# Two-layer hybrid decoder trunk: gate product and eight convolution taps placed between the sixth and the seventh key gather on GpSimd

## Chip, cores and metric

The kernel runs on one core of one Trainium2 chip. The metric is the device time of one execution in microseconds; of several runs the median counts.

## What is computed

Two consecutive decoder layers are run for one prompt of 256 tokens and for 8 samples of one token each. Each layer normalizes its input, projects it once and splits the result among four groups: a convolution group, an attention group with forget gates, a gated linear attention and a retention. Then come an output projection and a feed-forward part (a dense SwiGLU in layer 0, a top-2-of-8 expert SwiGLU in layer 1). The change concerns the first two groups:

```python
u = c_a * jax.nn.sigmoid(c_g)
y, conv_new = causal_dwconv(u, conv_buf, lw['conv_w'], lw['conv_b'])       # width 31, per channel
out_a = jax.nn.silu(layer_norm(y, lw['conv_ln_g'], lw['conv_ln_b']))
...
# a sample's attention: its new query against 2048 past keys, gathered by page_table
s_past = (jnp.einsum('bqhd,bkhd->bhqk', q, k_past) * scale + (gn[..., :, None] - gp[..., None, :]))
p = jax.nn.softmax(jnp.concatenate([s_past, s_new], axis=-1), axis=-1)
```

u has 256 channels, held as two tiles of 128 partitions.

## The kernel before, in words

Every engine has a program of its own, written out in order, and they meet on semaphores. Activations lie feature-major: 128 partitions hold features, the free axis holds 264 tokens (256 of the prompt, 8 of the samples). Z holds the 28 tiles of the input projection.

**The ring.** Six slots of 2 MB hold, in one fixed order of "units", the weights and the gathered pages (`ring_units`, L197). For a layer this order is: input projection units in0, in1, in2, then key 0, in3, key 1, in4, key 2, in5, key 3, in6, key 4, in7, key 5, key 6, key 7, then the modulation weights ada4 to ada11, the value gathers v0 to v7, in layer 0 the first four modulation units of layer 1, and out0, out1. A unit may be loaded once the unit six places before it has been used (`wait_slot_free`, L504). So key 5 waits for key 2's use, key 6 for the use of in5 by TensorE's projection, key 7 for key 3, ada4 for in6, ada5 for key 4, ada6 for in7, ada7 for key 5, ada8 for key 6 and ada9 for key 7. SP issues the weight loads (L600) in this order. GpSimd issues the gathers (L709) in this order, since only an indirect DMA can follow the page table.

**GpSimd's queue** (L648 to L716) is, for each layer: two loads of the conv state (UB, L699), gathers of keys 0, 1, 2, then eight small gathers of forget values (L686) and two loads of recurrent states (SG and SR in the tile ST, L715, L716), gathers of keys 3 to 7, then `glu` and `taps`, then the eight value gathers. `glu` (L655) waits for ScalarE's sigmoid of the gate and for the four state loads (states_in), and multiplies a by the gate, for the samples (L661) and for the prompt (L662, into UP). `taps` (L666) does the prompt's convolution, 31 taps. Tap 0 is one product into y (L673); each later tap is a product into O (L673) and a sum into y (L675). Each instruction works on 128x512 elements and is waited for before the next. At the end a memset (L677) signals conv_taps.

**VectorE** computes a sample's key scores from the gathered keys: `key_scores(b)` is one product of 128x4096 in place (L1735) and one reduction (L1736), which frees the slot. Keys 0 and 1 are done between other steps, keys 2 to 7 one after the other. Then follow fifteen small chained sums (L1779, the suffix sums of forget values), the row terms (L1787 to L1790), the prompt's attention rows (L1793 to L1801), and the samples' softmax (L1805 to L1824), which asks TensorE for five small products in between. Only then does it wait for conv_taps and finish the convolution (L1833 to L1849), upon which the gated linear attention begins.

**TensorE** does all input projections (L764), the prompt's score products (L929 to L932), then waits for each head's probabilities before it transposes them (L769) and multiplies by values (L947, L948). Between these steps it does "fill", a set number of background steps of the modulation rows (L819) and later of the value products (L827), in a fixed order: the table FILL says how many steps each place has in layer 0 and layer 1. In layer 0 they are 16 steps at 's', one at each 'pt', 4 at 'snew', 8 at 'suf', 8 at 'sumb' and 8 at 'mean'; a modulation unit has 8 steps. Layer 1 has 16 at 's', one at each 'pt', none at 'snew', 1 at 'suf', 6 at 'mxt'.

**ScalarE** copies finished banks to SBUF, computes exponentials and stores results.

Of the kernel before, what the change touches and what calls it, by code (L numbers as in the profile page):

```python
# [32 lines left out]
NS = 8  # L33
# [4 lines left out]
KW = 31  # L38
# [137 lines left out]
for _l in range(L):  # L176
    ROWS_OF.append([('ada', _l, i) for i in range(ADA1, NADA)])
    ROWS_OF[_l] += [('pv', _l, i) for i in range(NS // 2)]
    if _l + 1 < L:
        ROWS_OF[_l] += [('ada', _l + 1, i) for i in range(ADA1)]  # L180

FILL = {'s': (16, 16), 'pt': (1, 1), 'snew': (4, 0), 'suf': (8, 1), 'mxt': (0, 6), 'mxb': (0, 0),
        'sumb': (8, 0), 'mean': (8, 0), 'var': (0, 0), 'gate': (4, 0), 'lag': (14, 8), 'kq': (8, 8),
        'gk': (8, 16), 'gx': (5, 8), 'gs': (4, 0), 'gn': (8, 9), 'rr': (0, 16),
# [77 lines left out]
def trunk_kernel(nc, xT, cT, vt, consts, conv_in, gla_in, ret_in, ptr, cache_k, cache_v, cache_logf,  # L262
# [3 lines left out]
    with ctx:  # L266
# [50 lines left out]
        def v_(l, name, i=0, n=1):  # L317
            return VT[:, l, VCOL[name] + i:VCOL[name] + i + n]
# [82 lines left out]
        def small(a, n=1, rows=P):  # L401
            return SM[0:rows, a:a + n]
# [70 lines left out]
        def unit(u):  # L473
            return slot((UPOS[u] + SHIFT) % NSLOT)

        def unit_full(u):

            n, pages = UPOS[u], u[0] in 'kv'
            count = sum((v[0] in 'kv') == pages for v in UNITS[n % NSLOT:n + 1:NSLOT])
            return (pages_full if pages else slot_full)[n % NSLOT], 16 * count  # L480
# [23 lines left out]
        def wait_slot_free(eng, u):  # L504
            n = UPOS[u]
            if n >= NSLOT:
                wait_unit_used(eng, UNITS[n - NSLOT])
            if NEXT <= n < NEXT + NSLOT:

                if (n + SHIFT) % NSLOT < NLOW:  # L510
                    eng.wait_ge(flow_ready, max(q for q in range(NFP) if q % NRAW // 2 == (n + SHIFT) % NSLOT) + 1)
                else:
                    eng.wait_ge(fpiece_used, NFP)
# [134 lines left out]
        @block.gpsimd  # L648
        def _(pool):
            chain = Chain(pool, pool_chain)  # L650
            pool.dma_start(IDXI[:, :], ptr).then_inc(page_idx, 16)
            chain(nc.gpsimd.memset(UP[:, :, 0:KW - 1], 0.0))
            G = nc.gpsimd

            def glu(l):  # L655

                ca = Z[:, ZT['ca']:ZT['ca'] + 2, :]
                cg = Z[:, ZT['cg']:ZT['cg'] + 2, :]
                pool.wait_ge(ev["glu_gate"], l + 1)
                pool.wait_ge(states_in, 64 * (l + 1))  # L660
                chain.add(G.tensor_tensor(UB[:, :, :, KW - 1], ca[:, :, NP:T], cg[:, :, NP:T], ALU.mult))  # L661
                G.tensor_tensor(UP[:, :, KW - 1:], ca[:, :, 0:NP], cg[:, :, 0:NP], ALU.mult).then_inc(ev["glu"], 1)  # L662
                chain.wait()
                pool.wait_ge(ev["glu"], l + 1)

            def taps(l, first, last):  # L666

                y = Z[:, ZT['ca']:ZT['ca'] + 2, 0:NP]
                cw = v_(l, 'conv_w', 0, 2 * KW).rearrange("p (c k) -> p c k", c=2)
                t = O[:, :, 0:NP]  # L670
                for k in range(first, last):
                    w = cw[:, :, k:k + 1].to_broadcast([P, 2, NP])
                    chain(G.tensor_tensor(y if k == 0 else t, UP[:, :, k:k + NP], w, ALU.mult))  # L673
                    if k:
                        chain(G.tensor_tensor(y, y, t, ALU.add))  # L675
                if last == KW:
                    G.memset(small(249), 0.0).then_inc(ev["conv_taps"], 1)  # L677
                    pool.wait_ge(ev["conv_taps"], l + 1)

            pool.wait_ge(idx_ready, L)  # L680

            def gather_logf(l):

                pool.wait_ge(ev["fox_qk"], l + 1)
                for b in range(NS):
                    nc.gpsimd.indirect_dma_start(  # L686
                        scr[:, 3072 + b * TPP * NH:3072 + (b + 1) * TPP * NH], None,
                        cache_logf.rearrange("n l (s t) h -> (n l s) (t h)", t=TPP),
                        bass.IndirectOffsetOnAxis(ap=IDX[:, l, b:b + 1], axis=0)).then_inc(logf_in, 16)

            for l in range(L):
                if l:

                    pool.wait_ge(ev["cat"], l)
                    pool.wait_ge(stored, 16 * STORES_PER_LAYER * l)
                    pool.wait_ge(ev["dense_out"], 1)
                    chain(G.memset(UP[:, :, 0:KW - 1], 0.0))
                for c in range(2):
                    pool.dma_start(UB[:, c, :, 0:KW - 1], conv_in[l, :, c]).then_inc(states_in, 16)  # L699
                for kind, cache in (('k', cache_k), ('v', cache_v)):  # L700
                    rows = cache.rearrange("n l (s t) h d -> (n l s) (t h d)", t=TPP)
                    for b in range(NS):
                        u = (kind, l, b)

                        if (kind, b) == ('v', 0):
                            glu(l)
                            taps(l, 0, KW)
                        wait_slot_free(pool, u)
                        nc.gpsimd.indirect_dma_start(  # L709
                            unit(u), None, rows,  # L710
                            bass.IndirectOffsetOnAxis(ap=IDX[:, l, b:b + 1], axis=0)
                        ).then_inc(unit_full(u)[0], 16)
                        if (kind, b) == ('k', 2):
                            gather_logf(l)
                            pool.dma_start(SG, gla_in[l]).then_inc(states_in, 16)  # L715
                            pool.dma_start(SR, ret_in[l]).then_inc(states_in, 16)  # L716

        @block.tensor
        def _(pe):
# [133 lines left out]
            def background(jobs, count):  # L856

                for _ in range(count):
                    if emitted['job'] >= RPOS[jobs[-1]] + 1:
                        return  # L860
                    job, step = ROWJOBS[emitted['job']], emitted['step']
                    row_product(job, step)

                    if step == row_steps(job) // 2 - 1 and job != jobs[0]:
                        turn_rows(ROWJOBS[emitted['job'] - 1])
                    emitted['step'] += 1
                    if emitted['step'] == row_steps(job):
                        emitted['job'] += 1
                        emitted['step'] = 0
# [6 lines left out]
            for l in range(L):  # L876
                def fill(place):
                    background(ROWS_OF[l], FILL[place][l])

# [229 lines left out]
                if l % 2 == 0:  # L1109
# [7 lines left out]
                    for q, (kind, j, i) in enumerate(FSTREAM):  # L1117
                        wh, wl = dense_piece(q)
                        if kind != 'w2':
                            for t in range(2):  # L1120
                                n = 2 * PAIRS.index(('w1', j, i)) + t
                                if n >= 2:

                                    pe.wait_ge(silu_ready if kind == 'w1' else act_made, n - 1)
                                for c in range(KC):
                                    if q == 0 and t == 0:
                                        pe.wait_ge(hl_ready, c + 1)
                                    cols = slice(t * P, (t + 1) * P)
                                    ins = three(psum[t + 2 * (kind == 'w3')][:, 0:T], wh[:, c, cols], wl[:, c, cols],
                                                HH[:, c, :], HL[:, c, :], c == 0, c == KC - 1)  # L1130
                        else:
                            nk = FB[j][1] // P
                            pe.wait_ge(act_low, sum(w // P for _, w in FB[:j + 1]))
                            for mm_ in range(16 // nk if nk == 4 else KC):
                                m = 4 * i + mm_
                                if KC * j + m >= 4:
                                    pe.wait_ge(y_added, KC * j + m - 3)
                                for k in range(nk):
                                    cols = slice(mm_ * P, (mm_ + 1) * P)
                                    ins = three(psum[4 + m % 4][:, 0:T], wh[:, k, cols], wl[:, k, cols],  # L1140
                                                FAH[:, j % 2, k, :], FAL[:, j % 2, k, :], k == 0, k == nk - 1)
                                if mm_ < (4 if nk == 4 else KC) - 1:
                                    ins.then_inc(y_done, 1)
                        ins.then_inc(fpiece_used, 1)
# [1106 lines left out]
```

## Time and profile before

| | |
|---|---|
| median of 3 runs | 2071.99 us (2071.35 to 2073.03) |
| profiled execution: time, span | 2068.02 us, 2065.8 us |
| TensorE busy | 1894.0 us (92% of the span) |
| VectorE busy | 1454.2 us (70%) |
| ScalarE busy | 1035.7 us (50%) |
| GpSimd busy | 241.6 us (12%) |
| mean granted TensorE clock | 0.92 of full speed |
| GpSimd, between 145 and 236 us | 85.7 us busy of 91 |
| GpSimd, between 728 and 818 us | 85.1 us busy of 90 |

The span is the time from the first to the last record of the profiled execution; its own time has a little around it. Layer 0's part up to the output projection ends near 411 us, its dense part near 623, layer 1's mixing part near 992, and the rest is the experts. Times in rows are microseconds from the span's start. A timeline row reads: start, duration, engine, line, operation, written tile <- read tiles, shapes, count, and in brackets how long the engine had been idle and what ended the idle time. Engines: PE is TensorE, DVE VectorE, ACT ScalarE, POOL GpSimd, SP the queue of weight loads.

### The profile page before, as it was taken

The numbers are of one execution on the slowest core, as the hardware profiler recorded it, in microseconds if no ns is written. First come the engines' busy times: TensorE is split into PE (matmuls) and PEld (weight loads), VectorE is DVE, ScalarE is ACT, GpSimd is POOL, SyncE is SP. The second block draws the span as 40 slices with busy tenths as digits, with TensorE's granted clock in tenths as the row PEclk, the third lists the DMA queues.
The fourth block names the chain that finished last, engine by engine and source line by source line (L and its number), as shares of the span: only waits on it lengthen the run. The fifth ranks groups of instructions, "written<-read, shape, count | busy, mean of one in ns | idle before, by whom it ended". The sixth has DMA issues, their size and how long they took to land.

```text
span 2065.8 us, 27461 instructions
## 1 busy us (share of the span) xinstructions
PE 1894.0 (92%) x9772; PEld 1477.8 (72%) x9772; DVE 1454.2 (70%) x1712; ACT 1035.7 (50%) x1383; POOL 241.6 (12%) x191
## 2 busy tenths in 40 slices
PE   5998798889998994787799999999999999999998
PEld 2775354789996871446588887878878788887886
DVE  1679353445555794543588898988988889798987
ACT  1121322234332202420277777777777777777775
POOL 0159600000000398000000000000000000000000
PEclk7996697899999986887699999999999999999999
DMA  9489383355507693561199899998989989899893
GB/s 362 147 339 333 160 314 133 110 183 176 172 21 255 269 351 129 204 236 53 41 328 360 321 363 336 354 359 318 366 316 371 362 317 364 320 363 360 325 362 138
DMA packets 238516, 552.21 MB, mean 267 GB/s; under 512 B 14792, under 2 KB 43632, under 8 KB 234096
## 3 DMA queue, kind: packets, MB, share of 16 engines
q1 hardware_dynamic: 224736, 475.96, 64.1%
q0 software_dynamic: 5920, 70.23, 8.6%
q10 hardware_dynamic: 7792, 5.08, 0.8%
q8 instruction: 46, 0.75, 0.1%
q14 instruction: 22, 0.18, 0.0%
HBM read 546.16 MB, written 5.08 MB: 267 GB/s over the span
## 4 chain that ended last, share of the span: by engine, by line
PE 75%; POOL 10%; DVE 7%; issue 4%; ACT 2%; DMA 1%; SPq 0%; DVEq 0%; ACTq 0%; POOLq 0%
PE bank L801 18%; PE bank L803 18%; PE bank L802 18%; POOL Z L675 5%; POOL O L673 3%; PE bank L1105 3%; PE bank L769 2%; PE bank L764 2%; PE bank L1183 2%; PE bank L827 2%; PE bank L819 2%; POOL ring_high L686 2%; PE bank L1004 1%; PE bank L1285 1%; DMA ring_low<-w_ada 1%
## 5 line engine op out<-in xcount | busy, mean ns | idle before, releaser
L1674 DVE TENSOR_TENSOR WL<-ring_low,WH 128x1024 fp32r<-128x1024 f32 (+1 forms) x705 | 853.1, 1268 | 159.5 <-ACT WH L1373 81.3
L1576 ACT ACTIVATE WH<-ring_low 128x1024 fp32r<-128x1024 f32 x672 | 676.9, 1062 | 101.1 <-PE bank L803 99.3
L801 PE MATMUL bank<-WH,HGH 128*128 128x512 f32 x896 | 361.3, 403 | 4.3 <-DVE WL L1674 4.3
L803 PE MATMUL bank<-WH,HGL 128*128 128x512 f32 x896 | 350.6, 391 | 0.0
L802 PE MATMUL bank<-WL,HGH 128*128 128x512 f32 x896 | 350.1, 391 | 0.0
L801 PEld LDWEIGHTS bank<-WH,HGH 128*128 128x128 f32 x896 | 168.9, 189 | 41.8 <-DVE WL L1674 4.7
L803 PEld LDWEIGHTS bank<-WH,HGL 128*128 128x128 f32 x896 | 168.7, 188 | 36.3
L802 PEld LDWEIGHTS bank<-WL,HGH 128*128 128x128 f32 x896 | 169.0, 189 | 33.4
L801 PE MATMUL bank<-WH,ATH 128*128 128x512 f32 x448 | 175.8, 392 | 0.0
L803 PE MATMUL bank<-WH,ATL 128*128 128x512 f32 x448 | 174.5, 390 | 0.0
L802 PE MATMUL bank<-WL,ATH 128*128 128x512 f32 x448 | 174.3, 389 | 0.0
L764 PE MATMUL bank<-H,ring_low 128*128 128x264 f32 (+2 forms) x576 | 133.3, 393 | 6.5 <-DVE H L1668 5.7
L764 PEld LDWEIGHTS bank<-H,ring_low 128*128 128x128 f32 (+2 forms) x576 | 107.0, 187 | 31.1 <-issue 9.7
L1373 ACT ACTIVATE WH<-ring_low 128x2048 fp32r<-128x2048 f32 x33 | 63.1, 1917 | 109.6 <-PE bank L803 109.6
L1363 ACT ACTIVATE Z<-bank 128x264 f32<-128x264 f32 (+2 forms) x56 | 21.8, 390 | 184.6 <-PE bank L764 184.6
L801 PE MATMUL bank<-HH,WH 128*128 128x264 f32 x352 | 101.0, 287 | 9.1 <-DVE HL L1674 9.1
L1581 ACT ACTIVATE ATH<-bank 128x512 fp32r<-128x512 f32 x56 | 33.5, 598 | 139.1 <-PE bank L769 139.1
L802 PE MATMUL bank<-HL,WH 128*128 128x264 f32 x352 | 100.7, 286 | 0.0
L803 PE MATMUL bank<-HH,WL 128*128 128x264 f32 x352 | 100.6, 286 | 0.0
L803 PEld LDWEIGHTS bank<-WH,ATL 128*128 128x128 f32 x448 | 84.1, 188 | 17.7
L802 PEld LDWEIGHTS bank<-WL,ATH 128*128 128x128 f32 x448 | 84.2, 188 | 17.0
L801 PEld LDWEIGHTS bank<-WH,ATH 128*128 128x128 f32 x448 | 84.1, 188 | 16.9
(368 smaller groups left out, 2718.3 us busy)
## 6 DMA issues: line engine op xcount, KB each, us to landing
ring_low<-moe_w SPq DMA_DIRECT2D x336, 1024.0 KB, 6.8
ring_low<-ffn_w SPq DMA_DIRECT2D x33, 1024.0 KB, 5.3
ring_low<-w_ada SPq DMA_DIRECT2D x16, 2048.0 KB, 13.8
ring_high<-w_ada SPq DMA_DIRECT2D x8, 2048.0 KB, 16.1
ring_low<-w_in SPq DMA_DIRECT2D x7, 2048.0 KB, 25.9
ring_low<-w_out SPq DMA_DIRECT2D x4, 2048.0 KB, 11.1
ring_high<-w_in SPq DMA_DIRECT2D x3, 2048.0 KB, 10.0
C<-consts SPq DMA_DIRECT2D x1, 1170.0 KB, 18.5
```

What stands on the lines that cost most here:

```text
L673: chain(G.tensor_tensor(y if k == 0 else t, UP[:, :, k:k + NP], w, ALU.mult))
L675: chain(G.tensor_tensor(y, y, t, ALU.add))
L686: nc.gpsimd.indirect_dma_start(scr[:, 3072 + b * TPP * NH:3072 + (b + 1) * TPP * NH], None, cache_logf.rearrange("n l (s t) h -> (n l s) ( ...
L764: ins = mm(psum[pos % 2][0:m, 0:T], w[:, c, col:col + m], H[:, c, :], start=(c == 0), stop=(c == KC - 1))
L769: return nc.tensor.transpose(out, src, ident[0:rows, 0:rows])
L801: mm(out, sh, mh, start=start, stop=False)
L802: mm(out, sh, ml, start=False, stop=False)
L803: return mm(out, sl, mh, start=False, stop=stop)
L1105: ins = mm(psum[m % 2][:, 0:T], w[:, c, (m % 4) * P:(m % 4 + 1) * P], CAT[:, c, :], start=(c == 0), stop=(c == KC - 1))
L1373: A(WH[:, q % NSPLIT, :], raw[q % NRAW], ACT.Copy).then_inc(fhigh_ready, 1)
L1576: A(WH2[:, n % (2 * NSPLIT), :], eraw[q % NRAW][:, n % 2 * HALF:(n % 2 + 1) * HALF], ACT.Copy).then_inc(high_ready, 1)
L1674: return tt_(out, full, high.bitcast(F32), ALU.subtract)
```

## The change

glu and the first eight taps (taps 0 to 7) are issued behind the gather of key 5 (b = NS - 3) and ahead of the gathers of keys 6 and 7; the other 23 taps follow behind the gather of key 7 and ahead of the value gathers. The instructions are the same, and so are their waits.

```diff
+TAPS_EARLY = 8
...
                     for b in range(NS):
                         u = (kind, l, b)
 
-                        if (kind, b) == ('v', 0):
-                            glu(l)
-                            taps(l, 0, KW)
                         wait_slot_free(pool, u)
                         nc.gpsimd.indirect_dma_start(
...
                             pool.dma_start(SG, gla_in[l]).then_inc(states_in, 16)
                             pool.dma_start(SR, ret_in[l]).then_inc(states_in, 16)
-
-
+                        if (kind, b) == ('k', NS - 3):
+                            glu(l)
+                            taps(l, 0, TAPS_EARLY)
+                        if (kind, b) == ('k', NS - 1):
+                            taps(l, TAPS_EARLY, KW)
```

## Rows read from the trace of the kernel before

**Rows 1.** The page's chain that ended last, by engine, then by line.
```profile
PE bank L801 18%; PE bank L803 18%; PE bank L802 18%; POOL Z L675 5%; POOL O L673 3%; PE bank L1105 3%; PE bank L769 2%; PE bank L764 2%; PE bank L1183 2%; PE bank L827 2%; PE bank L819 2%; POOL ring_high L686 2%; PE bank L1004 1%; PE bank L1285 1%; DMA ring_low<-w_ada 1%
```

**Rows 2.** Timeline of GpSimd, layer 0, state load to second tap.
```profile
117.24 0.61 POOL L716 DMA_DIRECT2D ST<-ret_in  x1
...
143.00 0.94 POOL L709 DMA_INDIRECT ring_high<-cache_k,IDX  x1 [21.33 <-PE bank L764]
...
145.27 0.24 POOL L661 TENSOR_TENSOR UB<-Z 128x16 f32<-128x16 f32 x1
...
146.89 5.33 POOL L673 TENSOR_TENSOR Z<-UP,VT 128x512 f32<-128x512 f32 x1
152.29 1.04 POOL L673 TENSOR_TENSOR O<-UP,VT 128x512 f32<-128x512 f32 x1
153.41 1.27 POOL L675 TENSOR_TENSOR Z<-Z,O 128x512 f32<-128x512 f32 x1
```

**Rows 3.** Timeline of VectorE, layer 0, end of the softmax and later.
```profile
233.00 1.42 DVE L1824 TENSOR_TENSOR PR<-PR,SM 128x512 f32<-128x512 f32 x1
235.83 0.74 DVE L1833 TENSOR_TENSOR ring_high<-UB,VT 128x248 f32<-128x248 f32 x2 [1.41 <-POOL SM L677]
...
296.46 0.69 DVE L1902 TENSOR_TENSOR Z<-Z 128x512 f32<-128x512 f32 x1
```

**Rows 4.** Timeline of VectorE, layer 1: key 6, end of the softmax, wait.
```profile
738.18 4.42 DVE L1735 TENSOR_TENSOR ring_low<-ring_low,ring_high 128x4096 f32<-128x4096 f32 x1
...
807.87 1.58 DVE L1824 TENSOR_TENSOR PR<-PR,SM 128x512 f32<-128x512 f32 x1
818.24 0.74 DVE L1833 TENSOR_TENSOR ring_high<-UB,VT 128x248 f32<-128x248 f32 x2 [8.79 <-POOL SM L677]
```

**Rows 5.** DMA issues, us to landing: issued at 117.24, 143.00, 632.39, 633.71.
```profile
ST<-ret_in POOLq DMA_DIRECT2D x1, 512.0 KB, 5.6
...
ring_high<-cache_k,IDX POOLq DMA_INDIRECT x1, 8.7
...
ring_low<-cache_k,IDX POOLq DMA_INDIRECT x1, 10.9
...
ring_low<-cache_k,IDX POOLq DMA_INDIRECT x1, 16.8
```

**Rows 6.** Timeline of VectorE, layer 0: products of keys 3, 5, 6, 7; suffix sums.
```profile
129.32 4.43 DVE L1735 TENSOR_TENSOR ring_high<-ring_high 128x4096 f32<-128x4096 f32 x1 [11.51 <-DMA ring_high<-cache_k,IDX]
...
146.90 4.42 DVE L1735 TENSOR_TENSOR ring_low<-ring_low,ring_high 128x4096 f32<-128x4096 f32 x1
...
155.69 4.41 DVE L1735 TENSOR_TENSOR ring_high<-ring_high 128x4096 f32<-128x4096 f32 x1
...
164.47 4.63 DVE L1735 TENSOR_TENSOR ring_high<-ring_high 128x4096 f32<-128x4096 f32 x1
...
173.77 17.33 DVE L1779 TENSOR_TENSOR ring_high<-ring_high 128x32 f32<-128x32 f32 x15
```

**Rows 7.** Timeline of SP, layer 0: the loads of ada4 to ada7.
```profile
158.03 9.15 SPq L600 DMA_DIRECT2D ring_low<-w_ada  x4
```

**Rows 8.** Timeline of TensorE: first transposes of layers 0 and 1; a fill between.
```profile
200.26 0.90 PE L769 MATMUL bank<-C,ring_high 128*128 128x128 f32 x3 [3.09 <-DVE ring_high L1801]
...
216.33 1.05 PE L819 MATMUL bank<-ring_low,CT 128*9 128x512 f32 x8
...
782.75 0.90 PE L769 MATMUL bank<-C,ring_high 128*128 128x128 f32 x3 [6.38 <-DVE ring_high L1801]
```

**Rows 9.** Timeline of GpSimd, layer 1: second state load, gather of key 6.
```profile
699.86 0.60 POOL L716 DMA_DIRECT2D ST<-ret_in  x1
...
725.64 0.94 POOL L709 DMA_INDIRECT ring_low<-cache_k,IDX  x1 [21.37 <-PE bank L764]
```

**Rows 10.** Windows: length, busy us of PE, PEld, DVE, ACT, POOL, then PEclk, DMA share, GB/s.
```profile
200.26:217.31 17.05, 14.11 (x51) 5.57 (x51) 5.46 (x10) 4.39 (x14) 16.03 (x14) 0.69 0.31 113
782.75:796.63 13.88, 10.94 (x43) 4.82 (x43) 5.46 (x10) 4.02 (x13) 13.07 (x11) 0.82 0.28 104
```

## The prediction

> **What bounds the kernel now.** I read the page's chain of waits first [rows 1]. Expert products fill most of it, but two lines of one GpSimd loop, L675 and L673, hold 5% and 3%, about 165 us of a span of 2065.8, and the change moves nothing else. The timeline of GpSimd shows where [rows 2]: in layer 0 the queue stands 21.33 us before the seventh key gather (143.00), and only behind the eighth come gate product and 31 taps. The timeline of VectorE shows who wants them [rows 3]: its last softmax operation starts at 233.00 and takes 1.42, then it waits 1.41 us for the taps. In layer 1 it waits 8.79 us [rows 4]. These two waits, 10.2 us together, are all that earlier taps can give by themselves. Behind them lies a second chain, nearly as long in layer 0: key gather, key scores, suffix sums, softmax, on VectorE, ScalarE and TensorE. It begins at the gathers that the change puts behind the taps. I number samples from 0, as the code does: key 6 is the seventh.
>
> **Where the taps may start.** glu waits for the two state loads. The second is issued at 117.24 and lands 5.6 us later [rows 2, 5], at 122.8; GpSimd is through with key 5 at 121.7 (143.00 less 21.33). From glu's first instruction to the first tap it is 1.62 us (145.27 to 146.89), so the taps start at 124.5.
>
> **What eight taps take.** Undisturbed, a product takes 1.04 us and a sum 1.27, with 0.08 between (152.29, 153.41). Eight taps are 8 products and 7 sums: 8 x 1.12 + 7 x 1.35 = 18.4 us. Alone they would end at 142.9, just when the gather is released. They are not alone. The first product took 5.33 us from 146.89, and VectorE's key product of 128x4096 ran from 146.90 for 4.42 [rows 2, 6]: GpSimd's instruction ended 0.90 after it. The other way round, the key product at 164.47 took 4.63 instead of 4.42. One waits until the other's instruction is over. The Trainium skill, "SBUF — State Buffer", section "SBUF: two separate sides", calls this an exclusive lock on a shared port pair, held for a whole instruction by a GpSimd one or by a VectorE one with two SBUF inputs, and the trace agrees (5.33 for 1.04); by that rule the sum is mine, without any lock it would be that of the first rival.
>
> Key products 3, 4 and 5 (the first at 129.32, then one each 8.8 us) now fall onto the moved taps. Laid end to end, M a product and A a sum: M0, M1, A1 and M2 run to 129.2 and A2 to 130.5; key product 3 lasts to 134.8 and holds M3, done at 135.7; A3, M4 and A4 reach 139.5; key product 4 holds M5 to 144.7; A5, M6 and A6 reach 148.5; key product 5 holds M7 to 153.7; A7 ends at 155.0. The gather of key 6 is issued at 155.4, that of key 7 at 156.6 (0.94 of instruction and 0.3 of issue each). That is 12.4 us later than 143.00, with 23 taps left.
>
> **What the late gather does.** Through its own waits for GpSimd, VectorE ends keys 3 to 5 some 1.5 us later, at 157.2. Before, key 6 was in time: issued at 143.00, landed 8.7 us on at 151.7, and VectorE started it at 155.69 [rows 5, 6]. From 155.4 it takes at least 8.7 again. SP sends four w_ada loads from 158.03 [rows 7], when before the gathers had landed; a gather beside weight loads took 10.9, one behind such a gather 16.8 [rows 5]. I take 9.8, the middle of 8.7 and 10.9, since it has the engines to itself for its first 2.6 us: it lands at 165.2, 9.5 later than 155.69. Key 7, at 156.6 + 16.8 = 173.4, is there before VectorE wants it at 174.0. So the suffix sums start 9.5 later than 173.77.
>
> Nothing up to the softmax takes this back. The fifteen suffix operations still run beside taps, as before. TensorE stood 3.09 us before it could transpose the first probabilities [rows 8], so it had no work to win time with. The w_ada loads that wait for keys 6 and 7 go out some 10 us later; the program wants them in the fills 'sumb' and 'mean', behind the softmax's own products, so I cost that at nothing, and if it weren't hidden, it would be a wait of TensorE at L819. The wait for the taps goes: 23 taps of 2.47 from 157.8, with two more holds of 4.1, end near 223, 20 us ahead of their need. And with GpSimd silent by then, the softmax's last product, 1.42 us, should take 0.69 like another of 128x512 at 296.46 [rows 3]: 0.7 back. **Layer 0: 9.5 - 1.4 - 0.7 = +7.4 us.**
>
> Layer 1 has the same pattern, 582.6 us later: state load at 699.86, gather of key 6 at 725.64 [rows 9], which the same laying out puts at 738.1 (+12.5). With 9.8 to land it is 747.9, against key 6's start at 738.18 [rows 4]: +9.7. TensorE stood 6.38 us there [rows 8], so again all of it passes. The wait for the taps was 8.8, and the last product goes from 1.58 to 0.69. **Layer 1: 9.7 - 8.8 - 0.9 = 0.0 us.**
>
> After this stage come dependent steps; weight loads go out as slots fall free, so both differences pass to the end. No instruction is added; the stores of the conv state wait for glu, and get it earlier than they did, which is worth nothing, since ScalarE reaches them after all projections. The sum is +7.4. On the profiled execution's own 2068.0 this gives 2075.4; that execution stood 4.0 below the runs' median of 2071.99, so for a median I say **2079.4 us**. A difference under 0.2%, 4.1 us, can't be told from none.
>
> **Rivals.**
> - *The taps fit the gap.* If the holds did not fall on the moved taps, they would end at 142.9, the gathers would go out on time, and only the two waits for taps would change: -1.4 - 8.8, or 2061.8. It is decided at key products 3 to 5. For it, 142.9 against 143.00 is a perfect fit; against it, the instruction of GpSimd that met such a product lasted it out. Chance 0.10.
> - *The same way, but small.* Key 6 lands in 8.7 in both layers (-2.2), and TensorE's clock helps: from the first transpose to the row-term product layer 0 took 17.05 us at a granted 0.69 of 2.4 GHz (it changed between 1.2 and 2.4 on the way), layer 1 13.88 at 0.82 [rows 10]. Less the eight fill products (1.05, at 216.33 [rows 8]) that only layer 0 has there, it loses 2.1 by the slower clock. A longer stand before may bring the clock of layer 1, which rose sooner after the longer of the two stands. That is -4.3: 2075.1, not to be told from none. Both must come: 0.17, and 0.03 for other ways to end level.
> - *The loads get in front.* If w_ada shares the engines with the gather from its start, 16.8 holds for key 6 too, +7 in each layer: 2093.4. But SP's loads start 2.6 us behind it. Chance 0.10.
> - *Gains that no row prices.* Many small operations of VectorE are longer beside taps, and fewer lie beside them. Over 4 us below none: 0.04.
>
> **How the numbers follow.** The forecast has the remaining 0.56. Slower by over 0.2% are the forecast and the late gather, 0.66; within 0.2% are 0.20; faster 0.14. The forecast's own bounds come from the landing, 8.7 to 10.9 in two layers: 2077.2 to 2081.6. To hold 8 in 10, the range takes in the small rival's 2075.1 and 8 us below it for gains that no row prices, and reaches upward over half-way to the late gather: 2067 to 2088. Outside lie the first rival, 0.10, and most of the late gather.
>
> **What would show it.** Right: tap instructions from 124.5, three of them over 5 us long before the gather; key 6 issued near 155 and 738; VectorE standing some 8 us before key 6 in both layers; taps done near 223 and 806 and no wait of L1833 for GpSimd; TensorE standing near 12 and 16 us before L769. Wrong: key 6 issued near 143 or started before 160; a wait of L1833 for GpSimd; a stretch from the first probabilities to L1833 that is 4 us shorter or more, which would make the late gather good.

## The result, and the profile after

| | before | changed |
|---|---|---|
| median, us | 2071.35 (2065.88 to 2073.09, 7 runs) | 2083.91 (2081.48 to 2095.36, 7 runs) |
| ratio | | 1.0075, 95% interval 1.0052 to 1.0098 |
| profiled execution: its time, span | 2068.02, 2065.8 | 2083.03, 2080.9 |

The change makes the kernel slower, by 0.5% to 1% in these runs. In later runs the ratio was 1.0041 (1.0002 to 1.0080, 10 runs, median 2082.71 beside 2073.89), so the loss is some 9 to 13 us by the medians, and its size is not known more closely than that. The prediction was slower, 2079.4, 2067 to 2088.

In the changed kernel's rows a tap product is L674, a tap sum L676, the key gather L707; from the fills on, each line is one higher than before. The page after, its first part and its chain by engine, then by line:

```profile
PE 1905.3 (92%) x9772; PEld 1482.6 (71%) x9772; DVE 1454.3 (70%) x1712; ACT 1036.0 (50%) x1383; POOL 256.3 (12%) x191
...
PE 76%; DVE 11%; POOL 5%; DMA 3%; issue 3%; ACT 2%; SPq 0%; DVEq 0%; ACTq 0%; POOLq 0%
PE bank L802 18%; PE bank L804 17%; PE bank L803 17%; PE bank L1106 3%; PE bank L770 3%; PE bank L820 3%; PE bank L765 2%; PE bank L1184 2%; DVE ring_high L1780 2%; PE bank L1005 2%; PE bank L828 2%; POOL ring_high L687 2%; POOL Z L676 1%; POOL O L674 1%; PE bank L1286 1%
```

The taps' two lines fell from 8% of the chain to 2%, as the change wants; the suffix sums (L1780) came onto it with 2%, which they had not held [rows 1]. The chain that was second is now the one that ends last. GpSimd, layer 0, from the first operation that needs the states to the gather of key 6:

```profile
124.37 0.22 POOL L662 TENSOR_TENSOR UB<-Z 128x16 f32<-128x16 f32 x1 [1.11 <-DMA ST<-ret_in]
...
132.01 5.10 POOL L674 TENSOR_TENSOR O<-UP,VT 128x512 f32<-128x512 f32 x1
...
141.01 5.10 POOL L674 TENSOR_TENSOR O<-UP,VT 128x512 f32<-128x512 f32 x1
...
150.02 5.10 POOL L674 TENSOR_TENSOR O<-UP,VT 128x512 f32<-128x512 f32 x1
...
156.74 0.96 POOL L707 DMA_INDIRECT ring_high<-cache_k,IDX  x1 [0.27 <-POOL Z L676]
```

Three tap products last 5.10 instead of 1.04, and the gather goes out at 156.74, where [rows 2] had 143.00. In layer 1 it is three tap sums that are held, 5.33 us each instead of 1.27, and the gather goes out at 750.01. VectorE, layers 0 and 1: the products of keys 3 and 6, the suffix sums, the softmax's last product and the conv's first.

```profile
130.73 5.49 DVE L1736 TENSOR_TENSOR ring_high<-ring_high 128x4096 f32<-128x4096 f32 x1 [11.31 <-DMA ring_high<-cache_k,IDX]
...
165.89 4.70 DVE L1736 TENSOR_TENSOR ring_high<-ring_high 128x4096 f32<-128x4096 f32 x1 [7.21 <-DMA ring_high<-cache_k,IDX]
...
184.24 17.34 DVE L1780 TENSOR_TENSOR ring_high<-ring_high 128x32 f32<-128x32 f32 x15
...
240.33 0.69 DVE L1825 TENSOR_TENSOR PR<-PR,SM 128x512 f32<-128x512 f32 x1
241.05 0.74 DVE L1834 TENSOR_TENSOR ring_high<-UB,VT 128x248 f32<-128x248 f32 x2
...
758.78 5.08 DVE L1736 TENSOR_TENSOR ring_low<-ring_low,ring_high 128x4096 f32<-128x4096 f32 x1 [8.18 <-DMA ring_low<-cache_k,IDX]
...
829.12 0.74 DVE L1834 TENSOR_TENSOR ring_high<-UB,VT 128x248 f32<-128x248 f32 x2
```

There is the new wait, 7.21 and 8.18 us, for the gather; the conv waits for no taps any more, yet starts at 241.05 and 829.12, where it had started at 235.83 and 818.24 after its waits [rows 3, 4]. TensorE shows the same delay, and, further on, something that no step of the prediction had:

```profile
210.49 0.90 PE L770 MATMUL bank<-C,ring_high 128*128 128x128 f32 x3 [11.55 <-DVE ring_high L1802]
...
263.05 3.09 PE L1005 MATMUL bank<-Z 64*128 64x128 f32 x16 [5.22 <-DVE Z L1861]
...
275.93 3.09 PE L1005 MATMUL bank<-ring_high 64*128 64x128 f32 x16
```

The same two batches of pair products of the linear attention in the kernel before:

```profile
257.29 3.09 PE L1004 MATMUL bank<-Z 64*128 64x128 f32 x16 [5.22 <-DVE Z L1860]
...
267.24 1.71 PE L1004 MATMUL bank<-ring_high 64*128 64x128 f32 x16
```

The second batch took 1.71 us before and 3.09 after. The windows (columns as in rows 10) say why. Before:

```profile
259.00:262.00 3.00, 3.00 (x17) 1.21 (x15) 2.41 (x6) 1.49 (x5) 0.00 (x0) 0.50 0.03 11
262.00:265.00 3.00, 2.28 (x24) 1.20 (x24) 0.48 (x1) 0.60 (x2) 0.93 (x1) 0.99 0.37 76
```

After:

```profile
278.00:281.00 3.00, 3.00 (x30) 1.46 (x30) 1.47 (x2) 0.00 (x0) 0.00 (x0) 0.57 1.00 423
281.00:284.00 3.00, 3.00 (x32) 2.51 (x26) 0.00 (x0) 1.35 (x6) 0.00 (x0) 1.00 0.27 109
```

TensorE came back from 1.2 to 2.4 GHz some 5 us after the first batch began in the kernel before (262 less 257.29), and over 17 us after it in the changed one (the mean of 0.57 over 278 to 281 puts the rise near 280.6; less 263.05). From the start of this stage on VectorE to its last operation, the level stage from here on, it was 36.7 us before and 41.8 after.

So the shift of 5.2 us at the conv (235.83 to 241.05) had grown to 10.8 by the end of the level stage.

### The profile page after: what moved, and what is told of

It reads as the page before. It is cut to its first block, busy times and chain, and to the rows that moved or that the text cites. A ratio compares the mean times of both kernels' runs of the same rounds, so it can differ in the third digit from the quotient of the medians.

```text
span 2080.9 us, 27463 instructions
## 1 busy us (share of the span) xinstructions
PE 1905.3 (92%) x9772; PEld 1482.6 (71%) x9772; DVE 1454.3 (70%) x1712; ACT 1036.0 (50%) x1383; POOL 256.3 (12%) x191
## 4 chain that ended last, share of the span: by engine, by line
PE 76%; DVE 11%; POOL 5%; DMA 3%; issue 3%; ACT 2%; SPq 0%; DVEq 0%; ACTq 0%; POOLq 0%
PE bank L802 18%; PE bank L804 17%; PE bank L803 17%; PE bank L1106 3%; PE bank L770 3%; PE bank L820 3%; PE bank L765 2%; PE bank L1184 2%; DVE ring_high L1780 2%; PE bank L1005 2%; PE bank L828 2%; POOL ring_high L687 2%; POOL Z L676 1%; POOL O L674 1%; PE bank L1286 1%
```

## The experiments

The readings to decide between. **Theory:** GpSimd's tap products wait out VectorE's key products, so the gather of key 6 goes out late, and the late gather is the cost. **Rivals:** the taps are only longer, and what the kernel pays is their own time; the gather is late but what is lost comes of something behind it. The experiments ran on three chips, each with runs of the kernel before beside them on the same chip, and each is compared with the median of those: 2073.89 (23 runs) for the second runs of both kernels and for five and twelve taps early; 2070.27 (29) for the products left out, the seven taps left out, and five taps with the suffix sums moved; 2072.25 (23) for the rest.

**Both kernels again**, for the spread.

> The kernel before, unchanged, for a second profile. Question: the stretch of the gated linear attention's levels, from VectorE's memset of the score tile (L1861) to its difference for the chunk keys (L1899), took 36.7 us in the first profile of the kernel before in layer 0 (257.5 to 294.2) and 42.1 us in layer 1 (838.2 to 880.3); in the changed kernel 41.8 and 46.9. The instructions are the same; TensorE's granted clock rose earlier in the first. Theory A (the clock's rise falls by chance from execution to execution): this profile shows other lengths than the first one in at least one layer, by 2 us or more. Theory B (the change sets it): 36.7 and 42.1 again, within 0.5.

> The changed kernel, unchanged, for a second profile. Key gather 6 at 155 to 157 and 749 to 751 again, and no wait of VectorE's L1834 for GpSimd. For the stretch of the levels (L1862 to L1900 here) Theory A: other lengths than 41.8 and 46.9 in at least one layer, by 2 us or more, and so a time that is nearer to 2079 in some executions. Theory B: 41.8 and 46.9 again.

The kernel before took 2069.03 and its span was 2066.8. The changed kernel's median was 2082.71 (2073.99 to 2104.24, 10 runs), its span 2080.8. The kernel before ran from 2067.89 to 2090.28 on this chip: single runs of both kernels overlap, and only medians and intervals tell them apart. The level stage took 36.6 and 42.2 us in the second profile of the kernel before, as in the first; in that of the changed kernel it took 41.6 us in layer 0, as in the first, and 42.4 in layer 1 for 46.9, so theory B holds in layer 0 and theory A in layer 1. The gathers of key 6 went out at 158.51 and 753.43, later than expected. Up to layer 0's conv this profile differs from the first in where the states landed and what followed from it. GpSimd:

```profile
126.02 0.22 POOL L662 TENSOR_TENSOR UB<-Z 128x16 f32<-128x16 f32 x1 [4.63 <-DMA ST<-ret_in]
...
158.51 0.97 POOL L707 DMA_INDIRECT ring_high<-cache_k,IDX  x1 [0.27 <-POOL Z L676]
```

VectorE:

```profile
170.08 4.70 DVE L1736 TENSOR_TENSOR ring_high<-ring_high 128x4096 f32<-128x4096 f32 x1 [12.10 <-DMA ring_high<-cache_k,IDX]
```

And SP:

```profile
155.07 8.87 SPq L601 DMA_DIRECT2D ring_low<-w_ada  x4
```

The states landed late, so the taps began 3.1 us behind the 124.5 of the prediction, and the gather of key 6 now found SP's loads issued 3.4 us before it, not behind it. It took 11.6 us to VectorE's start (158.51 to 170.08), and VectorE waited 12.10. Both moved: counted from the first key product, the gather was 3.6 us later than in the first profile, and SP's loads 2.8 us earlier. In the first profile of the changed kernel SP's loads came 2.9 us after the gather:

```profile
159.68 17.09 SPq L601 DMA_DIRECT2D ring_low<-w_ada  x4
```

**Five taps early instead of eight.**

```diff
-TAPS_EARLY = 8
+TAPS_EARLY = 5
```

> Only five taps go ahead of key gather 6, not eight. My theory (two of VectorE's key products hold GpSimd for 4 us each, and the late gather is what costs): five taps with two holds end near 140 to 142, before the gather's release at 143; so the gather goes at 143 to 144.5 as before, key 6 starts within 1.5 us of where it did, both waits for the taps are gone, and the time is 8 to 10 us below the kernel before: 2062. Rival (what costs is the clock of TensorE that follows from VectorE no longer waiting for the taps, not the gather): slower than before by 5 to 10 us, as the changed kernel, since here too VectorE does not wait.

2069.31 median (2056.86 to 2082.20, 12 runs), ratio to the kernel before 0.9969 (0.9938 to 1.0001). GpSimd, layer 0:

```profile
130.55 5.10 POOL L674 TENSOR_TENSOR O<-UP,VT 128x512 f32<-128x512 f32 x1
...
138.21 1.27 POOL L676 TENSOR_TENSOR Z<-Z,O 128x512 f32<-128x512 f32 x1
143.64 0.97 POOL L707 DMA_INDIRECT ring_high<-cache_k,IDX  x1 [4.16 <-PE bank L765]
```

One tap product is held instead of three, the five taps are done at 139.5, and the gather waits for its slot as before and goes out at 143.64. This is 13.4 us below the changed kernel on the same chip, for three taps fewer ahead of the gather. The conv has no wait and starts at 231.94 and 815.08, 3.9 and 3.2 before the kernel before. The time is 7 us above the 2062 that I expected, and its interval still just includes no gain. Of the 3.9 us nothing is left at the first key product of layer 1, which starts 3.6 us later than in the first profile of the kernel before (665.65 for 662.04): 3.3 us go to layer 0's level stage with what leads up to it and 4.2 to the stretch behind it. Within layer 1 the conv then starts 6.8 us earlier.

**Twelve taps early.**

```diff
-TAPS_EARLY = 8
+TAPS_EARLY = 12
```

> Twelve taps go ahead of key gather 6, four more than in the change. My theory (the gather's delay passes in full through key scores and softmax): four taps of 2.47 without another hold, so key gather 6 is 9.9 us later than in the changed kernel in each layer (near 167 and 760), VectorE stands about 17 us before key 6, and the time is 20 us above the changed kernel: 2104, 1.5 to 1.7% above the kernel before. Rival (the slack behind the gather is larger than I think, and the changed kernel's loss comes from elsewhere): within 5 us of the changed kernel.

2105.68 median (2103.10 to 2114.63, 4 runs), ratio 1.0145 (1.0094 to 1.0196): 23.0 above the changed kernel. The gather goes out at 165.88 in layer 0 and TensorE stands 23.71 us before the first transpose:

```profile
222.13 0.90 PE L770 MATMUL bank<-C,ring_high 128*128 128x128 f32 x3 [23.71 <-DVE ring_high L1802]
```

Five, eight and twelve taps hold the same work in all; only its place differs.

**The three key products left out of the changed kernel.**

```diff
-                    d(tt_(k3, k3, bmid(QB[:, b, :], TPP), ALU.mult))
+                    if b not in (3, 4, 5):
+                        d(tt_(k3, k3, bmid(QB[:, b, :], TPP), ALU.mult))
```

> The changed kernel, in which VectorE leaves out the key products of keys 3, 4 and 5 (L1736 for these three; their reductions stay), so that the scores of these keys are no scores. Only GpSimd's times are asked for. My theory (a GpSimd operation and a two-operand VectorE product exclude each other): none of the first 15 tap instructions takes over 2 us, the eight taps need 18.4 us and key gather 6 goes within 1 us of its release by TensorE, near 143 to 145 and 726 to 728, where it was 156.7 and 750.0. Rival (something else makes every sixth instruction or so long, such as loading code): three instructions over 5 us stay, and the gather is as late as before.

2063.73 (one run), span 2061.9. GpSimd, layer 0:

```profile
127.62 0.22 POOL L662 TENSOR_TENSOR UB<-Z 128x16 f32<-128x16 f32 x1 [4.50 <-DMA ST<-ret_in]
...
129.21 1.04 POOL L674 TENSOR_TENSOR Z<-UP,VT 128x512 f32<-128x512 f32 x1
...
145.16 1.04 POOL L674 TENSOR_TENSOR O<-UP,VT 128x512 f32<-128x512 f32 x1
146.27 1.27 POOL L676 TENSOR_TENSOR Z<-Z,O 128x512 f32<-128x512 f32 x1
147.82 0.97 POOL L707 DMA_INDIRECT ring_high<-cache_k,IDX  x1 [0.27 <-POOL Z L676]
```

No tap product is longer than 1.05 ahead of the gather, and two of those behind it, which meet the products of keys 6 and 7, take 5.10 and 5.11. The eight taps take 18.3 us (129.21 to 147.54), beside the 18.4 of the prediction's sum for undisturbed ones. The gather is still 4.8 us behind [rows 2], because the state load landed late in this execution and the taps began at 129.2 instead of 124.5. So the holds are the key products' doing and nothing else's. That a GpSimd instruction that reads SBUF and a VectorE one with two SBUF inputs exclude each other for whole instructions is what the Trainium skill, "SBUF — State Buffer", section "SBUF: two separate sides", says of this pair; the 5.10 with the products and the 1.04 without them agree.

**The kernel before without the prompt's last seven taps, and the same with the gather of key 6 held back.** The second has a wait for the scores of the first six keys ahead of the gather, and nothing else.

```diff
-                for k in range(first, last):
+                for k in range(first, min(last, KW - 7)):
...
+                        if (kind, b) == ('k', NS - 2):
+                            pool.wait_ge(k_used, l * NS + NS - 2)
```

> The kernel before, with the prompt's last seven taps left out of the computation; glu and taps stay where they were. Taps end 17.3 us earlier (7 x 2.47), the gathers are untouched. My theory: what earlier taps can give by themselves are the two waits of VectorE (1.4 and 8.8 us) and its shorter last product: 11.8 us, about 2062 where the kernel before is at 2074. Second question, TensorE's clock in the stretch of the levels (memset of the score tile to the difference for the chunk keys): it took 36.6 us in layer 0 in two profiles of the kernel before and 41.7 in all four kernels in which VectorE no longer waits for the taps. If the missing wait does that, it is 41.7 here too and the gain is 5 us smaller (2067); if it is chance or the moved taps, 36.6.

> seven_out with one wait more: GpSimd issues key gather 6 only when VectorE has used key 5, near 156 and 739 (13 us later), with no tap moved. The late gather alone. My theory (a late gather passes in full through key scores and softmax): key 6 starts 10 us later than in seven_out in each layer, taps still end ahead of the softmax, and the time is 20 us above seven_out. Rival (the loss of the changed kernel is the meeting of taps and key products, the gather matters little): within 6 us of seven_out.

Seven taps less: 2067.76 (2062.26 to 2090.50, 10 runs), ratio 0.9987 (0.9955 to 1.0018). With the late gather: 2081.22 (2077.43 to 2088.81, 10 runs), ratio 1.0049 (1.0025 to 1.0072). The gather moved from 143.8 to 156.1 and the suffix sums from 175.7 to 184.0, and TensorE in the second kernel stands 14.17 us, for 3.70 in the first:

```profile
210.25 0.90 PE L771 MATMUL bank<-C,ring_high 128*128 128x128 f32 x3 [14.17 <-DVE ring_high L1803]
```

Here no tap stands ahead of the gather, no tap is held before it, and 2 x 7 taps of work are missing, and yet the kernel is where the changed one is. The late gather alone costs 13.5 us by the medians, below the 20 that I had put down, and makes a kernel that is 11.0 us above the kernel before. Where it costs them is seen in the two profiles, each counted from its own first key product: layer 0's conv starts 12.4 us later, its level stage and what leads up to it add 7.6, the stretch up to layer 1 gives 2.6 back, and in layer 1 the suffix sums start 10.7 us later but the conv only 2.5. In layer 1 the comparison isn't clean: from the first transposes to the conv TensorE's granted clock was 0.55 of 2.4 GHz in the kernel without a held gather, and 0.83 in the other. The first:

```profile
777.00:810.00 33.00, 23.30 (x67) 8.49 (x67) 11.74 (x27) 6.73 (x16) 16.98 (x16) 0.55 0.26 98
```

The second:

```profile
802.00:828.00 26.00, 16.22 (x67) 6.89 (x67) 11.76 (x28) 7.49 (x20) 17.06 (x16) 0.83 0.35 128
```

The same 67 matmuls took 23.3 and 16.2 us. The first of the two kernels also says what the waits for the taps were worth. I had expected 11.8 us, and the median is 2.5 below the kernel before, with an interval (0.9955 to 1.0018) that reaches from 9 below to 4 above. So the credit was hardly more than a fifth of what I took it for, as far as the median tells; its one profile can't say why, since in layer 1 it lost 7 us to that slow clock and 8.3 to a longer level stage (50.5 for 42.1).

**Five taps early, and the suffix sums ahead of key 3's scores.** The first profiles of both kernels show the fifteen suffix operations taking 17.33 and 17.34 us beside taps [rows 6]. They need nothing of the keys, and VectorE stands 11 us before key 3.

```diff
-TAPS_EARLY = 8
+TAPS_EARLY = 5
...
-                for b in range(2, NS):
-                    key_scores(b)
-                dve.wait_ge(k_used, NS * (l + 1))
+                key_scores(2)
...
+                for b in range(3, NS):
+                    key_scores(b)
+                dve.wait_ge(k_used, NS * (l + 1))
```

> A version meant to be faster: five taps ahead of key gather 6, and VectorE's suffix sums of the forget values (memset, fifteen sums and the total, 18.7 us beside taps) go between keys 2 and 3, where it stands 11 us and GpSimd is still free of taps. There they should take about 4 us (17 operations of 0.2) and delay nothing. My theory: in layer 0 TensorE then bounds (its fill lasts to 197, only 3 to 4 us before the first probabilities are there today), in layer 1 the end of the taps near 809: 3.5 and 5.5 us off five_taps, 9 us together, 2060. Rival (the softmax waits for TensorE's products anyway): as five_taps, 2069.

2062.14 median (2053.44 to 2077.48, 12 runs), ratio 0.9959 (0.9931 to 0.9986): faster than both kernels, 8.1 us below the kernel before.

**Eight taps early with the same move, and the move alone.** One keeps the change's late gather, the other keeps all taps behind the gathers.

> The changed kernel (eight taps early) with the suffix sums moved to between the scores of keys 2 and 3. Theory (the late gather costs because the chain gather, scores, suffix sums, softmax is the one that ends last, and the suffix sums beside taps are 13.6 us of it): with the suffix sums off that chain the late gather of key 6 (near 156 and 750) is covered again; the conv in layer 0 starts near 231, where five_suffix had it for TensorE's sake, in layer 1 it waits for the taps near 818, so the time is within 5 us of five_suffix, 2062 to 2067. Rival 1 (a late gather costs its lateness wherever the suffix sums stand): five_suffix plus the 14 us by which the changed kernel stands over five_taps, 2076. Rival 2 (the sums only move 13.6 us of each layer): changed kernel less 27, 2056.

> The kernel before with the suffix sums moved alone, all taps behind the key gathers as before. Theory: the chain up to the softmax becomes shorter, but the taps still end near 235 and 818, so VectorE's wait for them grows to 5 us or more in layer 0 and to 15 or more in layer 1 and nothing reaches the end: within 4 us of the kernel before. Rival (the suffix sums alone are the gain of five_suffix and the early taps give nothing): 8 us faster than the kernel before, as five_suffix.

With eight taps early: 2061.94 median (2053.08 to 2074.28, 12 runs), ratio 0.9958 (0.9936 to 0.9981). VectorE, layers 0 and 1:

```profile
118.28 3.72 DVE L1777 TENSOR_TENSOR ring_high<-ring_high 128x32 f32<-128x32 f32 x15
...
164.41 4.58 DVE L1736 TENSOR_TENSOR ring_high<-ring_high 128x4096 f32<-128x4096 f32 x1 [7.34 <-DMA ring_high<-cache_k,IDX]
...
230.12 0.74 DVE L1836 TENSOR_TENSOR ring_high<-UB,VT 128x248 f32<-128x248 f32 x2
...
806.46 0.74 DVE L1836 TENSOR_TENSOR ring_high<-UB,VT 128x248 f32<-128x248 f32 x2 [1.41 <-POOL SM L678]
```

The gather is as late as in the changed kernel (155.14) and VectorE waits 7.34 us for it, but the conv starts at 230.1, 11 us earlier than after the change, since TensorE now stands only 1.89 us before the first transpose:

```profile
199.09 0.90 PE L770 MATMUL bank<-C,ring_high 128*128 128x128 f32 x3 [1.89 <-DVE ring_high L1804]
```

So the late gather is harmless once the 13.6 us of slowed suffix sums are off its chain, and TensorE's own work up to the first transpose is within 1.9 us of being what bounds the stage; that is the theory's case, while a cost of the lateness wherever the sums stand would have given 2076. Where the gain comes from is another matter: against the first profile of the kernel before, layer 0's conv starts 5.7 us earlier, but at the first key product of layer 1 0.2 us of it is left (661.81 for 662.04), the level stage of layer 0 having taken 42.9 us for 36.7. Layer 1's conv then starts 11.8 us earlier (806.46 for 818.24), of which its level stage takes 4.9 back. The kernel with five taps and the move shows the same pattern. With the move alone, taps as before: 2067.94 median (2064.84 to 2078.29, 10 runs), ratio 0.9975 (0.9949 to 1.0002). There the taps end last, by more than before:

```profile
119.59 3.73 DVE L1776 TENSOR_TENSOR ring_high<-ring_high 128x32 f32<-128x32 f32 x15
...
237.00 0.74 DVE L1835 TENSOR_TENSOR ring_high<-UB,VT 128x248 f32<-128x248 f32 x2 [5.01 <-POOL SM L677]
...
819.65 0.74 DVE L1835 TENSOR_TENSOR ring_high<-UB,VT 128x248 f32<-128x248 f32 x2 [13.70 <-POOL SM L677]
```

What the shorter chain won, the wait for taps takes: 5.01 and 13.70 us, and this profile's span, 2067.1, is no shorter than those of the kernel before (2065.8 and 2066.8). Each edit shortens one of two chains of nearly the same length. For eight early taps the move is what decides: alone they cost 8.8 to 12.6 us, with it the kernel is 10.3 below the kernel before. For five the times don't show that the edits need each other: 4.6 and 4.3 us singly, each with an interval that includes none, and 8.1 together.

**The clock.** Two more profiles, of unchanged kernels.

> The kernel before once more, for the clock. Theory (the clock's rise in the stage of the linear-attention levels depends on what TensorE did before it, and the changed order makes it late in layer 0): levels 36 to 37 us in layer 0. Rival (where it rises is chance): near 41.7 at times.

> The changed kernel once more, for the clock. Theory: levels 41 to 42 us in layer 0 as in both profiles so far. Rival (chance): 36 to 37 at times. In layer 1 both allow 42 and 47, which both have been seen.

2084.13 and 2089.80 (one run each). With them, the level stage has been seen in 14 profiles; us from its start to its end on VectorE, and TensorE's second batch of pair products in layer 0:

| profile | layer 0 | second batch | layer 1 |
|---|---|---|---|
| kernel before, three times | 36.7, 36.6, 36.7 | 1.71 | 42.1, 42.2, 56.6 |
| seven taps out; suffix sums moved alone | 36.4; 36.7 | 1.71 | 50.5; 42.1 |
| changed kernel, three times | 41.8, 41.6, 41.8 | 3.09 | 46.9, 42.4, 56.6 |
| five taps; twelve taps; products out | 41.8; 41.6; 41.8 | 3.09 | 42.1; 42.2; 42.1 |
| gather held back | 41.5 | 3.09 | 42.2 |
| five, and eight, taps with suffix sums moved | 43.1; 42.9 | 3.09 | 47.0; 47.1 |

In layer 0 the five profiles with the gather on time and all taps behind it have 1.71, and the nine with taps moved or a gather held have 3.09, without exception. In windows of 1 us the granted clock rises 4 to 5 us after the first batch began in the five, 17 to 18 us in seven of the nine, and near 20 in the two with suffix sums moved. It goes with the order of work before the stage and not with chance. It isn't the conv's wait for the taps as such, since the kernel without seven taps has no such wait and has 1.71. What exactly sets it stays open. In layer 1 the length is chance: 42 to 57 us for the same kernel, the kernel before among them. The third profiles of the two kernels are alike in layer 1 with 56.6; between their spans, 2082.0 and 2087.6, there are 5.6 us.

## Why the prediction was right

Three pairs of profiles can be set side by side, and the differences of their spans are 15.1, 14.0 and 5.6 us. Their parts, us, each without the parts above it (a layer starts with its first key product on VectorE):

| part | first pair | second | third | predicted |
|---|---|---|---|---|
| before the first key product | 1.6 | -1.4 | -1.1 | 0 |
| from there to layer 0's conv | 3.6 | 14.7 | 3.8 | 7.4 |
| from there to the end of the level stage | 5.6 | 3.3 | 5.6 | 0 |
| up to the start of layer 1 | 0.9 | -2.8 | -2.7 | 0 |
| from there to layer 1's conv | -0.9 | -0.4 | 0.2 | 0.0 |
| layer 1's level stage and all behind it | 4.2 | 0.6 | -0.3 | 0 |

**The taps' holds: right.** It said three taps over 5 us and the gather of key 6 near 155 and 738, 12.4 and 12.5 later. Against the first key product it went out 12.1, 15.8 and 12.2 us later in layer 0, and 12.6 later in layer 1 of the first pair (at 750.01, the layer having started 11.7 us later). Of the other signs, TensorE's stand before layer 1's first transpose was 11.45 us in the first profile, not near 16, and another is weighed below.

**Where the taps start: a wait that I took as fixed.** The 124.5 rested on a state load of 5.6 us [rows 5]. In the second profile GpSimd waited 4.63 us for it, in the one without key products 4.50, in the others with taps moved 0.9 to 1.2. No gather stood behind that load before; now two do, and each us that it is late is a us for them.

**The landing: 9.8 was over by 1 when the gather went first, and short by 2 when it didn't.** From issue to VectorE's start it took 9.15 and 8.9 us in the first and third profile (8.8 in layer 1), with SP's loads 3 us behind the gather, and 11.6 in the second, with the loads 3.4 us ahead. So the third rival is half true: its order of the queues occurs, in one of three profiles, when the states land late; its price is near 3 us here, not the 7 of a gather that lands behind another; and the loads came first partly because they were 2.8 us earlier themselves.

**"Nothing up to the softmax takes this back": right up to the first probabilities, not behind them. Layer 0, +7.4: between what the profiles show.** The suffix sums took 17.34 as before and started 8.9 us later (without the late start) in the first pair, 13.8 in the second. Behind them, in the first pair, the stretch from the first probabilities to the copy of the new keys' scores was 18.2 us before and 16.1 after: the 2.1 us that the small rival wanted from TensorE's clock, in the layer for which it had priced them. They aren't safe: the stretch was 16.3 in the second profile of the kernel before and 20.6 in the second of the changed one. Another 0.8 came from small operations of VectorE that no longer stood beside taps (0.69 to 0.19, 0.56 to 0.23), which had been set at nothing. The wait and the last product gave the 2.1 foreseen: 8.9 - 2.1 - 0.8 - 2.1 = 3.9, for 3.6 measured. In the second pair the sums start 13.8 later, the stretch is 4.3 longer and the wait for taps was 3.9: 14.2, for 14.7 measured. By its own sign the prediction was half wrong here. It had named a stretch from the first probabilities to L1833 that is 4 us shorter or more as what would make the late gather good. That stretch, from the first transpose, was 35.6 us before and 30.6 after in the first pair and in the third, 5.0 shorter where its sum had 2.1, and so some 3 of the 7.4 us were taken back before the conv; in the second pair it was 0.9 longer.

**Layer 1, 0.0: right, -0.9 to +0.2.** In the first pair: 9.5 of lateness (9.7 predicted) less 8.8 of wait, 0.9 of the last product and 0.8 of small operations are -1.0.

**The step that was missing: "both differences pass to the end".** They did, but the level stage behind the conv did not stay as long as it was: +5.0 to 5.1 us in layer 0 in each pair, since TensorE stayed at 1.2 GHz some 13 us longer. In two of the three pairs 2.8 and 2.7 us came back by the start of layer 1. Layer 1's level stage gave 4.7 in the first pair, which is chance.

So the predicted +7.4 stands between what the two kinds of execution of the changed kernel show up to the conv, 3.6 to 3.8 and 14.7, and what lies between the conv and layer 1 adds 0.6 to 6.5. The medians' 12.6 and 8.8 lie inside this. The direction and the mechanism were right, and the closeness of the number is in part luck: layer 0 was over by half in two pairs and under by half in the third, and a level stage that had been put at nothing filled the gap. The terms can also be weighed by medians, with the two kernels without the last seven taps. The late gather, 19.2 us in the sum (9.5 and 9.7), cost 13.5; the waits and last products, 11.8 in the sum (1.4, 0.7, 8.8 and 0.9), gave 2.5, each with 6 us of uncertainty or more. By the medians both were set too high, and the errors cancel in part: 11.0 left, for 7.4. How often the states land late can't be told from three profiles, so the split of the median between the two kinds stays open.

The rival in which the taps fit the gap fell at the three key products, as its condition said, and the kernel that leaves them out comes near what it would have been: one run, 2063.73, 6.5 us below its kernel before, where the rival had 10.2. That run isn't the rival's case in full, since its gather was still 4.8 us behind [rows 2] and VectorE had six products less to do.

## What to carry to other kernels

Before GpSimd work of two SBUF operands is put into a gap, count the long two-operand products that VectorE starts in that time and add each in full; then ask what stands behind it in GpSimd's queue, for a gather that goes out 12 us late costs more than the wait that was to be removed, and it inherits every load for which the work ahead of it waits. Where two chains end nearly together, shorten both and read the waits, since the one that isn't shortened takes the gain: here the moved suffix sums alone left waits of 5.0 and 13.7 us for the taps, eight early taps alone cost 8.8 to 12.6 us, and both together gave -10.3. And measure what a wait is worth at the end before taking it as a credit: 11.8 us of waits and last products were worth 2.5 in the median. Small VectorE operations belong where GpSimd is silent.

## What was unexpected of the hardware

- Fifteen sums of 128x32 took 17.33 us beside taps and 3.72 with GpSimd silent: 1.16 us of an operation for 0.25. One tap instruction of 1.04 to 1.27 us per small operation is what they paid, which suggests a price per instruction and not per element; that was not tried by itself.
- TensorE's granted clock came back to 2.4 GHz 4 to 5 us into the pair products with one order of the work before them and 17 to 20 us with others, the same in each profile of one kernel in layer 0; in layer 1 the stage took 42.1, 46.9, 50.5 or 56.6 us, and one kernel showed 42.2 and 56.6. Such steps of 4 to 5 us and more are larger than the effect of many edits. The kernel before ran from 2065.77 to 2091.89 on one chip.
